# Expert layers: the norm's scale behind the router, router weights loaded a stage ahead, token rows stored from ScalarE, state load merged into the projection

**Profile.** How to read it: one execution, slowest core, us unless ns; L and a number is a source line. 1 busy time by engine, 2 the same in 40 slices (tenths; PEclk the granted TensorE clock), 3 DMA queues, 4 the chain that set the end, 5 groups by cost and what they waited for, 6 DMA issues and landing times. The chain is left out here.

```text
span 3221.2 us, 34972 instructions
## 1 busy us (share of the span) xinstructions
PE 2865.9 (89%) x13359; PEld 1627.2 (51%) x13359; DVE 989.3 (31%) x1999; ACT 507.9 (16%) x886; POOL 95.0 (3%) x150
## 2 busy tenths in 40 slices
PE   8999999989995999999978879997997996989993
PEld 5676766533332777666753254454445443543331
DVE  2102133211113222210045564455456453221113
ACT  2002210211112011001021131122113110131111
POOL 0000000000000000000000000000000000000001
PEclk9999999989996999999988779998998998989996
DMA  5333433588995432343419929956993994489996
GB/s 151 107 114 118 134 119 109 191 314 347 359 405 197 132 124 84 101 142 121 127 41 397 418 102 352 407 212 231 402 365 106 396 409 166 159 328 388 347 381 237
DMA packets 297233, 752.24 MB, mean 234 GB/s; under 512 B 45696, under 2 KB 105676, under 8 KB 287412
## 3 DMA queue, kind: packets, MB, share of 16 engines
q1 hardware_dynamic: 282348, 677.48, 57.3%
q0 software_dynamic: 8960, 65.02, 5.1%
q10 hardware_dynamic: 5792, 7.90, 0.7%
HBM read 676.70 MB, written 199.44 MB: 272 GB/s over the span
## 5 line engine op out<-in xcount | busy, mean ns | idle before, releaser
L2667 DVE SCALAR_TENSOR_TENSOR ring<-ring,small,psum 128x512 f32<-128x512 f32 x512 | 355.7, 743 | 406.1 <-PE psum L2609 405.4
L1257 PE MATMUL psum<-x_norm,ring 128*128 128x320 f32 x1280 | 349.2, 435 | 0.0
L1257 PEld LDWEIGHTS psum<-x_norm,ring 128*128 128x128 f32 x1280 | 244.6, 191 | 103.0 <-issue 3.1
L2013 PE MATMUL psum<-x_norm,ring 128*128 128x320 f32 x1024 | 279.0, 435 | 6.3 <-DMA ring<-in_l_w_up 6.3
L306 PE MATMUL psum<-x_norm,ring 128*128 128x320 f32 x1024 | 278.5, 435 | 4.0 <-DVE x_norm L242 4.0
L2013 PEld LDWEIGHTS psum<-x_norm,ring 128*128 128x128 f32 x1024 | 195.3, 191 | 88.7 <-DMA ring<-in_l_w_up 6.8
L306 PEld LDWEIGHTS psum<-x_norm,ring 128*128 128x128 f32 x1024 | 196.0, 191 | 86.6 <-issue 6.4
L2609 PE MATMUL psum<-ring 72*128 72x512 bf16 x512 | 182.7, 406 | 31.2 <-DVE ring L2667 22.2
L701 PE MATMUL psum<-ring,x_norm 128*64 128x512 f32 x896 | 197.6, 596 | 0.0
L2598 PE MATMUL psum<-ring,x_norm 128*32 128x256 f32 x2048 | 172.9, 411 | 27.2 <-DMA ring<-in_state_mlstm_C 26.4
L701 PE MATMUL psum<-arena,x_norm 128*64 128x512 f32 x768 | 171.8, 602 | 3.6 <-DMA arena<-in_moe_w_up 3.6
(11 more groups left out here) (456 smaller groups left out, 2890.2 us busy)
## 6 DMA issues: line engine op xcount, KB each, us to landing
ring<-in_state_mlstm_C SPq DMA_DIRECT2D x256, 512.0 KB, 7.6
out_s_m_C<-ring SPq DMA_DIRECT2D x256, 512.0 KB, 7.1
ring<-in_l_w_up SPq DMA_DIRECT2D x64, 1024.0 KB
ring<-in_moe_w_gate SPq DMA_DIRECT2D x112, 512.0 KB
ring<-in_moe_w_up SPq DMA_DIRECT2D x112, 512.0 KB
arena<-in_moe_w_down SPq DMA_DIRECT2D x112, 512.0 KB
arena<-in_moe_w_gate SPq DMA_DIRECT2D x96, 512.0 KB
arena<-in_moe_w_up SPq DMA_DIRECT2D x96, 512.0 KB
```

The source lines that it names most:

```text
L1257: mm = pe.matmul(m.psum[:, t, 0:T], slots[:, s, k, t * P:(t + 1) * P], m.XN[:, KPS * s + k, :], start=(s == 0 and k == 0), stop=(s == SLOT ...
L2013: mm = pe.matmul(m.psum[:, t, 0:T], slots[:, s, k, t * P:(t + 1) * P], m.XN[:, KPS * s + k, :], start=(s == 0 and k == 0), stop=(s == SLOT ...
L2667: dve.scalar_tensor_tensor(part_c, part_c, wcol[:, h, bass.ds(b, 1)], m.psum[:, 5 + e, :], ALU.mult, ALU.add).then_inc(updated, 1)
```

**Old kernel.**

- time, median of 3 runs: 3223.09 us (3222.06 to 3224.28)
- time of the profiled execution: 3223.03 us
- its span: 3221.2 us
- TensorE busy (matmul): 2865.9 us, 89%
- VectorE busy: 989.3 us, 31%
- ScalarE busy: 507.9 us, 16%
- mean granted TensorE clock: 0.937
- HBM over the span: 272 GB/s

**Computes.**

```python
def rmsnorm(x, g):
    y = xf * lax.rsqrt(jnp.mean(xf * xf, axis=-1, keepdims=True) + EPS)
    return (y * g).astype(x.dtype)

for layer in range(2):
    x = x + mixer(rmsnorm(x, norm_mix_g[layer]))   # layer 0: RG-LRU and GLA, layer 1: mLSTM
    x = x + hier_moe(rmsnorm(x, norm_ffn_g[layer]))

def hier_moe(xn, ...):
    gp = softmax(xf @ w_rg + b_rg)                 # 4 groups, the best one taken
    el = (xf @ w_re + b_re).reshape(N, 4, 4)       # 16 experts, the best two of the group
    ...
    h = silu(xf @ w_gate[e]) * (xf @ w_up[e])      # D_EXPERT = 256
    y = (h * gates) @ w_down[e]
```

**Patch.** In the expert layers the router's matmuls take rows that are scaled by the gain alone, made by ScalarE and VectorE in turn; the reciprocal root, now one column for each token tile, scales the logits (with the bias) and the token rows as they leave PSUM. The squares are summed in the stage before, by ScalarE and VectorE, and TensorE sums the total over partitions in three small matmuls. The router's weights are loaded in the stage before, into a buffer no longer used. ScalarE issues the stores of the token rows. In the mLSTM stage the convolution state is loaded, turned and added within the projection's block, and its norm sums the squares on VectorE, with one matmul over the total.

```diff
+        self.wr_in = nc.alloc_semaphore("router_in")
+        self.wr = view(self.keep32, 0, DC, 20)
...
+def load_router(m, I, layer, sp):
+    sp.dma_start(m.wr[:, :, 0:NG], I["moe_w_rg"][layer].rearrange("(c p) g -> p c g", p=P)).then_inc(m.wr_in, 16)
+    sp.dma_start(m.wr[:, :, NG:20], I["moe_w_re"][layer].rearrange("(c p) g -> p c g", p=P)).then_inc(m.wr_in, 16)
...
         self.sq = view(m.arena, 20480, 2, T)
-        self.rstd = view(m.arena, 20480 + 2 * T, T)
-        self.squared, self.summed, self.root, self.normed = (
-            ctx.enter_context(signal(m, name)) for name in ("squared", "summed", "root", "normed"))
+        self.rstd = self.total = view(m.arena, 20480 + 2 * T, T)
+        self.squared, self.added, self.summed, self.root, self.normed = (
+            ctx.enter_context(signal(m, name)) for name in ("squared", "added", "summed", "root", "normed"))
 
     def scalar(self, act):
         for c in range(DC):
-            if c >= 2:
-                act.wait_ge(self.summed, c - 1)
-            act.activation(self.sq[:, c % 2, :], self.m.x[:, c, :], ACT.Square).then_inc(self.squared, 1)
+            if c >= 3:
+                act.wait_ge(self.added, c - 2)
+            out = self.sq[:, c % 2, :] if c else self.total
+            act.activation(out, self.m.x[:, c, :], ACT.Square).then_inc(self.squared, 1)
         act.wait_ge(self.root, 1)
         act.activation(self.rstd, self.rstd, ACT.Sqrt).then_inc(self.root, 1)
 
     def tensor(self, pe):
-        for c in range(DC):
-            pe.wait_ge(self.squared, c + 1)
-            pe.matmul(self.m.psum[:, 7, 0:T], self.m.ones[:, :], self.sq[:, c % 2, :], start=(c == 0),
-                      stop=(c == DC - 1)).then_inc(self.summed, 1)
+        pe.wait_ge(self.added, DC)
+        pe.matmul(self.m.psum[:, 7, 0:T], self.m.ones[:, :], self.total, start=True, stop=True).then_inc(self.summed, 1)
 
     def vector(self, dve):
-        dve.wait_ge(self.summed, DC)
+        for c in range(1, DC):
+            dve.wait_ge(self.squared, c + 1)
+            dve.tensor_tensor(self.total, self.total, self.sq[:, c % 2, :], ALU.add).then_inc(self.added, 1)
+            dve.drain()
+        dve.drain().then_inc(self.added, 1)
+
+    def scale(self, dve):
+        dve.wait_ge(self.summed, 1)
         dve.tensor_scalar(self.rstd, self.m.psum[:, 7, 0:T], 1.0 / D, EPS, ALU.mult, ALU.add).then_inc(self.root, 1)
         dve.wait_ge(self.root, 2)
...
+class Squares:
+
+
+    def __init__(self, m, ctx):
+        self.m = m
+        self.total = view(m.arena, 20480, T)
+        self.sq = view(m.arena, 20480 + T, 2, T)
+        self.made, self.added = (ctx.enter_context(signal(m, n)) for n in ("squares_made", "squares_added"))
+
+    def square(self, act, c):
+        if c >= 3:
+            act.wait_ge(self.added, c - 2)
+        out = self.sq[:, c % 2, :] if c else self.total
+        act.activation(out, self.m.x[:, c, :], ACT.Square).then_inc(self.made, 1)
+
+    def add(self, dve, c):
+        dve.wait_ge(self.made, c + 1)
+        dve.drain()
+        dve.tensor_tensor(self.total, self.total, self.sq[:, c % 2, :], ALU.add).then_inc(self.added, 1)
...
+            if conv:
+                conv.load_state(sp, conv.state, conv.rows, conv.state_in)
             for s in range(used_slots):
...
+                pe.wait_ge(conv.state_in, 16)
+                conv.turn_state(pe, conv.rows, conv.bank, conv.turned)
             if norm:
                 norm.tensor(pe)
+            if conv:
+                pe.wait_ge(conv.state_added, 1)
...
+            if squares:
+                for c in range(DC):
+                    i, cb, t = c // (cbs * TPB), c // TPB % cbs, c % TPB
+                    act.wait_ge(by_dve[cb], (i + 1) * TPB + t + 1)
+                    squares.square(act, c)
...
+                conv.spread_bias(dve)
+                dve.wait_ge(conv.turned, 1)
+                conv.add_state(dve, conv.bank, conv.tmp)
+                dve.drain().then_inc(conv.state_added, 1)
+            if norm:
+                norm.scale(dve)
...
+                for n in range(DC):
+                    i, cb, t = n // (cbs * TPB), n // TPB % cbs, n % TPB
+                    dve.wait_ge(tile_done[cb], i * TPB + t + 1)
+                    dve.tensor_tensor(m.x[:, n, :], m.x[:, n, :], m.psum[:, cb * TPB + t, 0:T], ALU.add).then_inc(by_dve[cb], 1)
+                    if n >= 2:
+                        squares.add(dve, n - 1)
+                squares.add(dve, DC - 1)
+                return
...
-            sp.dma_start(wr[:, :, 0:NG], I["moe_w_rg"][layer].rearrange("(c p) g -> p c g", p=P)).then_inc(w_in, 16)
-            sp.dma_start(wr[:, :, NG:20], I["moe_w_re"][layer].rearrange("(c p) g -> p c g", p=P)).then_inc(w_in, 16)
...
                 if u == 13:
-                    for j, (t0, n) in enumerate(TILES):
-                        sp.wait_ge(tok_kept, 4 * j + 4)
-                        sp.dma_start(m.x_rows[t0:t0 + n, :], x_tok[0:n, j, :]).then_inc(rows_stored, 16)
                     sp.wait_ge(rows_stored, 48)
...
-            norm.tensor(pe)
-            pe.wait_ge(w_in, 64)
+            for j, (t0, n) in enumerate(TILES):
+                mm = pe.matmul(m.psum[0:n, 7, 4 * j:4 * j + 4], squares_total[:, t0:t0 + n], m.ones[:, 0:4], start=True,
+                               stop=True)
+            mm.then_inc(sq_summed, 1)
+            pe.wait_ge(m.wr_in, 32 * (layer + 1))
             for c in range(DC):
-                pe.wait_ge(norm.normed, c + 1)
+                pe.wait_ge(x_scaled_dve if c % 2 else x_scaled_act, c // 2 + 1)
                 mm = pe.matmul(m.psum[0:20, 4, 0:T], wr[:, c, :], xn[:, c, :], start=(c == 0), stop=(c == DC - 1))
...
-            norm.scalar(act)
+            for c in range(0, DC, 2):
+                act.activation(xn[:, c, :], m.x[:, c, :], ACT.Copy, scale=param(m, "norm_ffn_g", layer * DC + c)).then_inc(
+                    x_scaled_act, 1)
+            act.wait_ge(sq_var, 1)
+            act.activation(rstd[:, 0:2], rstd[:, 0:2], ACT.Sqrt)
+            act.activation(rstd[0:64, 2:3], rstd[0:64, 2:3], ACT.Sqrt).then_inc(sq_root, 1)
             act.wait_ge(logits, 1)
...
-                act.copy(rows, m.psum[0:n, i % 4, :].rearrange("t (q k c) -> t q k c", q=4, c=DC)).then_inc(tok_kept, 1)
+                if i == 0:
+                    act.wait_ge(rstd_made, 1)
+                act.activation(rows, m.psum[0:n, i % 4, :].rearrange("t (q k c) -> t q k c", q=4, c=DC), ACT.Copy,
+                               scale=rstd[0:n, j:j + 1]).then_inc(tok_kept, 1)
+                if g == 3:
+                    t0 = TILES[j][0]
+                    act.wait_ge(tok_kept, i + 1)
+                    act.dma_start(m.x_rows[t0:t0 + n, :], x_tok[0:n, j, :]).then_inc(rows_stored, 16)
...
-            norm.vector(dve)
+            dve.wait_ge(sq_summed, 1)
+            dve.tensor_scalar(rstd[:, 0:2], m.psum[:, 7, 0:8:4], 1.0 / D, EPS, ALU.mult, ALU.add)
+            dve.tensor_scalar(rstd[0:64, 2:3], m.psum[0:64, 7, 8:9], 1.0 / D, EPS, ALU.mult, ALU.add)
+            dve.drain().then_inc(sq_var, 1)
+            for c in range(1, DC, 2):
+                dve.tensor_scalar(xn[:, c, :], m.x[:, c, :], param(m, "norm_ffn_g", layer * DC + c), None,
+                                  ALU.mult).then_inc(x_scaled_dve, 1)
+            dve.wait_ge(sq_root, 1)
+            dve.reciprocal(rstd[:, 0:2], rstd[:, 0:2])
+            dve.reciprocal(rstd[0:64, 2:3], rstd[0:64, 2:3])
+            dve.drain().then_inc(rstd_made, 1)
...
-                dve.tensor_tensor(logit[0:n, j, :], m.psum[0:n, 5, 20 * j:20 * j + 20], bias[0:n, :], ALU.add)
+                if j == 0:
+                    dve.wait_ge(w_in, 32)
+                dve.scalar_tensor_tensor(logit[0:n, j, :], m.psum[0:n, 5, 20 * j:20 * j + 20], rstd[0:n, j:j + 1], bias[0:n, :],
+                                         ALU.mult, ALU.add)
...
             for u in range(3):
                 load_out(u)
+            load_router(m, I, 0, sp)
...
+            act.wait_ge(stored, 16 * (B + 1))
+            for c in range(DC):
+                act.wait_ge(out_added, 16 + c + 1)
+                squares.square(act, c)
...
                 add_out(t)
+                if t >= 18:
+                    squares.add(dve, t - 17)
+            squares.add(dve, DC - 1)
...
-    conv.begin(nc, I["state_mlstm_conv"], view(m.arena, 0, DI), view(m.ring, 0, IC, B, 3))
+    conv_state = (I["state_mlstm_conv"], view(m.arena, 0, DI), view(m.spare, 0, IC, B, 3), 4)
     linear(nc, m, I["l1_w_up"][0][:, 0:DI], DC, lambda k: m.XN[:, k, :],
-           copy_to=lambda n: xm[:, bass.ds(n, 1), :].squeeze(1), conv=conv, norm=("norm_mix_g", DC))
+           copy_to=lambda n: xm[:, bass.ds(n, 1), :].squeeze(1), conv=conv, conv_state=conv_state, norm=("norm_mix_g", DC))
...
             norm.load_z(sp)
+            load_router(m, I, 1, sp)
...
```

(25 more changed lines are left out.)

**Forecast.** The prediction took TensorE to wait on chains of short steps in three stretches: 3223 us less 24 (12 for each of two expert layers) and 10 (mLSTM start) gives 3189 us, range 3174 to 3206.

**Effect.** New time over old: 0.9889, so faster.

The changed kernel takes 3188.81 us (median of 3 runs, 3187.13 to 3189.97) against 3223.09 us before: ratio 0.9889, 95% interval 0.9875 to 0.9903. It is 34.3 us faster. Busy shares hardly move (TensorE matmul 2836.8 us, 89%; VectorE 996.5 us; ScalarE 516.5 us; mean granted clock 0.936), so the gain is waiting taken out of a few stretches, and it is best read from the instants at which the stages begin.

A forecast was written before the change was run, and what follows sets the result against it.

The forecast's parts named there:

- The wait ahead of the router: Second expert layer, stage start to router matmuls, 15.4 us of squares, root and scalings: 14 us of it would go.
- 2 us from faster router matmuls: Expert layers: router matmuls, 11.70 us before, would follow close behind the projection's and save 2 us.
- 2 us from stores that don't queue behind weights: Expert layers: token-row stores, landing 11.10 us after issue behind prefetched weights, would save 2 us off that queue.
- what leaves such a chain leaves the time: Premise for all three stretches: TensorE waits for a chain of short steps, so any step removed shortens the time.
- The start of the loop: Expert stages: savings of 14, 2 and 2 us, less 1 to 3 us, start each expert loop 15 us sooner.
- The tail: End of the projection before the expert stage: squares after the last tiles give back 1 to 3 us.
- 3 us lost in each loop to the weight stream: Expert loops wait for weights in places, so the 15 us earlier start counts only 12 us at each layer's end.
- the feared case: ScalarE's stores compete with weights, both expert loops become weight-bound and lose 20 us each: 3229 us; slower given 0.03.
- The mLSTM start: mLSTM stage: state load, squares and weight prefetch overlap, saving 10 us of 13.8 us before the first projection matmul.

**Why the prediction was right.**

**The outcome and its main cause.** The forecast was 3189 us, the time 3188.81 us (ratio 0.9889). The main cause is that TensorE's wait between the start of an expert stage and its expert loop fell from 55.7 and 56.7 us to 42.5 and 41.8 us, 28 of the 33 us by which the span shrank. It fell because two chains that both have to end before the first gather were shortened together: the norm's scale left the router's path, and the token rows' stores left the queue of the prefetched weights. With the stores given back to SyncE the kernel took 3216.73 us (ratio 0.9977); with the stores alone moved in the kernel before it took 3219.25 us (ratio 0.9992). The second cause is the start of the mLSTM stage, 31.2 us before and 20.6 us after.

**The wait ahead of the router: right in size, not by itself.** The forecast took 14 us out of the 15.4 us between stage start and the router's matmuls. They now begin 0.8 us in, so 14.6 us went in the second layer, and 15.9 us in the first (16.6 before). But with everything changed except the stores' queue, the loops began only 2.2 us sooner in the first layer and 0.9 us later in the second.

**2 us from faster router matmuls: wrong, and small.** From the first to the last of them it was 11.7 us before and 10.8 us after in the second layer, 10.5 and 10.8 us in the first.

**2 us from stores that don't queue behind weights: the step that failed as a cause.** The forecast began from "what leaves such a chain leaves the time" and added the norm's 14 us and the stores' 2 us as if each stood alone. They don't: stage to loop took 55.5 and 55.8 us with the stores' move alone, 53.5 and 57.6 us with everything but it, and 42.5 and 41.8 us with both. With SyncE issuing the stores behind its 26 weight loads, they took 16.1 to 17.8 us to land, and the routing result stood ready for 14 and 19.5 us before the gather could go (642.1 to 656.4 and 2815.3 to 2834.9). From ScalarE's queue they took 6.6 to 8.4 us, and the routing result was the last to come. In the trace before, the store's end and the routing result lay within about 3 us of each other in the second layer (2838.1 and 2835.4) and less than 2 us in the first, so either alone could win only that.

**The start of the loop: 3 us less than forecast.** The forecast had 14 + 2 + 2 = 18 us, less 1 to 3 for the squares of the projection's last tiles, and took the lowest result, 15. Measured from stage start to loop, the second layer gained 14.6 us ahead of the router, 0.9 us in its matmuls and 2.5 us from there to the first gather (23.2 before, 20.7 after), and lost 3.2 us in the gather, which now runs among weight loads and holds TensorE 9.5 us where it held it 6.3 us: 14.9 us in all, but for rounding. In the first layer the same terms are 15.9, -0.4, 0.3 and -2.6 us: 13.2 us. The gather's loss was not in the forecast. The tail was right: TensorE's pause ahead of the stage grew by 1.2 and 2.4 us. So 12.0 and 12.5 us are left where the forecast had 15.

**3 us lost in each loop to the weight stream: wrong.** The loops take 351.6 and 352.2 us, and 376.0 and 373.7 us, before and after. Over all six profiled executions, whose loops began 42 to 58 us into their stages, they took 349.8 to 352.2 and 372.0 to 376.2 us. The wait for weights on the chain is still there (19.84 us before, 20.49 us after) and moves with the loop. By the code a load is issued when a buffer has been consumed, so an earlier loop draws earlier loads. And the prefetch, resumed sooner, had no pause in it any more. By the same rows the feared case, two loops bound by weights, didn't come.

**The mLSTM start: right in size, partly wrong in cause.** 10 us were forecast, 10.6 us measured. With the state's block put back, the stretch took 28.7 us: 8.1 us belong to the merge, and 2.5 us to the norm's new sum, which the forecast didn't count.

**What hides in the agreement.** The hit to within 1 us is partly luck. The 3 us by which each loop's start fell short of the forecast were made up by the 3 us that each loop was to lose and didn't. And single stretches of unchanged code differ by some 3 us between executions, so an agreement to 1 us can't be the work of the sum.

**What to carry to other kernels.**

Where two chains meet at one wait and end within a few microseconds of each other, shortening one alone is worth no more than those few microseconds, and the gains can't be sized one by one; look for what comes second before sizing a step, and for what comes third (here the router's weights, which cost 4 us in each layer when they were loaded in the stage itself). A short transfer that others wait for doesn't belong behind a bulk prefetch on the same queue: given another queue, it landed in 8 us where it took 16, and the loops that use the bulk took as long as before (351.6 and 352.2 us, 376.0 and 373.7 us, which is within the spread between executions). Before counting an earlier start as lost to a weight stream, see what releases its loads: here the loop itself frees the buffers, and the loads moved with it.

**What the runs showed of the hardware.**

The gap between the two queues was larger than expected: the six stores of token rows, of 0.5 to 1 MB, landed 16.1 to 17.8 us after issue behind 13 MB of weights on SyncE's queue, and 6.6 to 8.4 us after issue from ScalarE's, with the DMA engines at about 410 GB/s in both cases. The issue itself cost SyncE 1.08 to 1.65 us behind those loads, the first of which had cost it 0.42 us, and ScalarE 0.34 to 0.51 us. The gather that GpSimd issues takes longer among weight loads: the first one of a stage landed in 9.0 and 9.3 us among them, and in 6.4 and 6.2 us in the kernel before, where the loads had landed ahead of it.
